# Long-convolution taps tied to the next group, two input buffers, cross products packed with the diagonal ones

**Trace summary.** One profiled execution on the slowest core, in us unless ns is written; L12 is line 12 of the kernel. 1 busy time (PEld: TensorE's weight loads), 2 busy tenths in 40 slices (PEclk: granted clock), 3 DMA queues, 4 the chain that ended last, 5 costly groups with the idle time before them and its releaser, 6 DMA issues.

```text
span 2909.1 us, 34457 instructions
## 1 busy us (share of the span) xinstructions
PE 2869.3 (99%) x12914; PEld 2315.9 (80%) x12914; DVE 1867.6 (64%) x2387; ACT 1310.2 (45%) x1805; POOL 139.5 (5%) x237
## 2 busy tenths in 40 slices
PE   7999999999999999999999999999999999999998
PEld 5888877777778888888888888777777788888887
DVE  5444479999997654444554436889999866554445
ACT  5322256666664434222342224566676534442223
POOL 1000001110001000000000000100100010000000
PEclk9999999999999999999999999999999999999999
DMA  6333233333335433333333333333333463333332
GB/s 194 97 97 95 81 93 100 106 101 96 104 91 180 110 102 94 96 98 96 94 104 99 94 100 95 91 92 90 103 103 96 116 180 92 95 108 95 101 90 84
DMA packets 532024, 301.88 MB, mean 104 GB/s; under 512 B 17039, under 2 KB 521751, under 8 KB 531895
## 3 DMA queue, kind: packets, MB, share of 16 engines
q1 hardware_dynamic: 511888, 261.65, 31.8%
q0 software_dynamic: 17296, 37.29, 4.3%
q10 hardware_dynamic: 2711, 1.21, 0.2%
HBM read 280.54 MB, written 19.53 MB: 103 GB/s over the span
## 4 chain that ended last, share of the span: by engine, by line
PE 83%; ACT 0%; issue 0%; DMA 0%; POOL 0%; DVE 0%; ACTq 0%
PE bank L1270 78%; PE bank L1425 2%; PE bank L1461 1%; PE bank L1401 0%; PE bank L1416 0%; PE bank L1477 0%; PE bank L1469 0%; PE bank L1408 0%; PE bank L1502 0%; DMA LB<-l_image 0%; ACT hhi L800 0%; PE bank L1305 0%; PE bank L1321 0%; POOL RB L401 0%; ACT o_tm L866 0%
## 5 line engine op out<-in xcount | busy, mean ns | idle before, releaser
L1270 PE MATMUL bank<-uhi,whi 128*128 128x512 f32 x1952 | 767.9, 393 | 13.4 <-DVE ulo L938 11.2
L877 DVE TENSOR_TENSOR wlo<-wraw,whi 128x1024 fp32r<-128x1024 f32 x496 | 605.9, 1223 | 266.8 <-ACT whi L505 256.8
L1270 PE MATMUL bank<-hhi,whi 128*128 128x512 f32 x1952 | 767.9, 393 | 2.2 <-ACT tg L710 2.2
L1270 PE MATMUL bank<-ulo,whi 128*128 128x512 f32 x1952 | 761.0, 390 | 0.0
L1270 PE MATMUL bank<-hlo,whi 128*128 128x512 f32 x1952 | 760.7, 390 | 0.0
L1270 PE MATMUL bank<-hhi,wlo 128*128 128x512 f32 x1952 | 760.5, 390 | 0.0
L1270 PE MATMUL bank<-uhi,wlo 128*128 128x512 f32 x1952 | 760.5, 390 | 0.0
L505 ACT ACTIVATE whi<-wraw 128x1024 fp32r<-128x1024 f32 x496 | 521.5, 1054 | 422.6 <-PE bank L1270 405.7
L1270 PEld LDWEIGHTS bank<-uhi,whi 128*128 128x128 f32 x1952 | 367.0, 188 | 101.3 <-issue 11.7
L1270 PEld LDWEIGHTS bank<-hhi,whi 128*128 128x128 f32 x1952 | 366.8, 188 | 89.8 <-issue 11.7
L1270 PEld LDWEIGHTS bank<-uhi,wlo 128*128 128x128 f32 x1952 | 367.0, 188 | 77.4
(11 more groups left out here) (212 smaller groups left out, 1902.3 us busy)
## 6 DMA issues: line engine op xcount, KB each, us to landing
wraw<-in_ffn_w_up SPq DMA_DIRECT2D x179, 512.0 KB, 3.8
wraw<-in_w_in SPq DMA_DIRECT2D x160, 512.0 KB, 4.0
wraw<-in_ffn_w_down SPq DMA_DIRECT2D x64, 512.0 KB, 3.8
wraw<-in_ssd_w_out SPq DMA_DIRECT2D x32, 512.0 KB, 4.4
wraw<-in_ffn_w_down SPq DMA_DIRECT2D x32, 384.0 KB, 3.3
y_spill<-yz POOLq DMA_DIRECT2D x16, 512.0 KB, 3.3
yraw<-y_spill POOLq DMA_DIRECT2D x32, 256.0 KB, 3.9
wraw<-in_conf_w_out SPq DMA_DIRECT2D x16, 512.0 KB, 4.5
```

Source lines behind the costliest of these rows:

```text
L877: v_.tensor_tensor(wlo[:, t % RING, :], wraw[:, t % RING, :], f32(whi[:, t % RING, :]), ALU.subtract).then_inc(lo_ready, 1)
L1270: ins = t_.matmul(out, a[:, slot, w], b[:, at + k, :], start=start and k == 0 and a is whi and b is hi, stop=stop and k == nk - 1 and a is ...
```

**Starting point.**

- time, median of 3 runs: 2915.68 us (2913.25 to 2916.3)
- profiled execution: 2910.87 us, span 2909.1 us
- PE busy: 2869.3 us, 99%
- DVE busy: 1867.6 us, 64%
- ACT busy: 1310.2 us, 45%
- chain that ended last: PE 83%, of it the slabs' line L1270 78%
- granted TensorE clock: 0.996

**Reference program.**

```python
u = _rms_norm(x, mix_norm[i])
proj = u @ w_in[i]
p_glu, p_z, p_xbc, p_dt, p_gate = jnp.split(proj, splits, axis=-1)
# conformer branch: v = a * sigmoid(gate), 31-tap depthwise conv, layer norm, silu, v @ w_out
# ssd branch: 5-tap conv and silu on xbc; per group of 4 heads, in chunks of 128 tokens,
#   both directions: y = sum_s C_t.B_s * exp(sum dt*A) * dt_s * x_s, + x * D;
#   gated group rms norm with z; @ w_out
x = x + (g_a * y_a + g_b * y_b) @ w_o[i]
```

**Patch.** Long convolution: unit g-1 is done wholly in group g, 31 taps in fixed slices, and `vp` has two buffers. Decays: the cross products stand in the same pack as the diagonal ones, in banks 4 and 5, and the first request's masks are all written by ScalarE but in the first group of a layer. The sum of squares moves from the head of slice 1 to the end of slice 0, behind its taps, and its matmul from behind slab 1 to behind slab 0. At the head of a mixer one copy and the loads of the decay images are reordered.

```diff
-        TAPS_AT = [(7, 5, 3, 5, 2, 0, 3, 2)] * (NG - 1) + [(6, 5, 3, 3, 5, 2, 6, 4), (4, 3, 1, 5, 3, 3, 4, 2)]
...
+        TAP_SLICES = [(0, 8), (8, 14), (14, 18), (18, 23), (23, 25), (25, 25), (25, 29), (29, DWK)]
...
 # VectorE, group, slice t
-                    if t == 1 and norm:
-                        dve.wait_ge(gsq, n * 2 + 2)
-                        v_.tensor_tensor(sq[:, 0, :], sq[:, 0, :], sq[:, 1, :], ALU.add).then_inc(gsq_sum, 1)
...
                     if t == 1 and slabs and ssd:
                         dve.wait_ge(slab_done, (s4 * 4) + 2 + RING)
...
-                        need(dve, unit_done, G - VPS + 1)
-                        dve.wait_ge(c_out, max(G - VPS + 1, 0) * 16 + 16)
+                        need(dve, unit_done, G - 1)
+                        dve.wait_ge(c_out, max(G - 1, 0) * 16 + 16)
...
-                    taps = taps_of[g - 1][t] if g else []
+                    taps = range(*TAP_SLICES[t]) if ssd else ()
                     for k in range(max(len(taps), TAPS)):
                         if slabs and t >= 4 and k < TAPS and k != TAPS // 2:
                             conv_tap_of(t - 4, k)
                         if k < len(taps):
-                            unit_tap(*taps[k])
+                            unit_tap(taps[k])
+                    if t == 0 and norm:
+                        dve.wait_ge(gsq, n * 2 + 2)
+                        v_.tensor_tensor(sq[:, 0, :], sq[:, 0, :], sq[:, 1, :], ALU.add).then_inc(gsq_sum, 1)
...
 # TensorE, decays
-                    by_act = 2 if r else 1 if H % NG else 0
+                    by_act = r or H % NG
...
                     for c in range(2):
-                        pe.wait_ge(e_ready, H * EPG + r * EPR + 2 * c + 1)
                         rows = seg_rows(1 - c, c)
-                        t_.matmul(bank[2 + 4 * c][:, :], LB[rows, H % 2, 1, r, :], RB[rows, H % 2, r, :], start=True, stop=True).then_inc(seg_ps, 1)
+                        ins = t_.matmul(bank[4 + c][:, :], LB[rows, H % 2, 1, r, :], RB[rows, H % 2, r, :], start=True, stop=True)
...
 # TensorE, group, slice t
+                        if t == 2 and norm and ssd:
+                            pe.wait_ge(gln, n + 1)
...
-                    if t == 1 and norm:
+                    if t == (0 if ssd else 1) and norm:
                         pe.wait_ge(gsq_sum, n + 1)
                         if ssd:
-                            pe.wait_ge(sc_ready, H * 2 + 1)
-                        t_.matmul(bank[4][:, :], ones[:, :], sq[:, 0, :], start=True, stop=True).then_inc(gst_ps, 1)
+                            pe.wait_ge(*((tg_ready, G + 1) if slabs else (gate_ready, L * 2 * KD + gate + 1)))
+                        t_.matmul(bank[0 if ssd else 4][:, :], ones[:, :], sq[:, 0, :], start=True, stop=True).then_inc(gst_ps, 1)
...
                     if t == 4 and ssd:
-                        seg_cross(1)
-                        if norm:
-                            pe.wait_ge(gln, n + 1)
-                        pe.wait_ge(sc_ready, H * 2 + 2)
+                        pe.wait_ge(e_ready, H * EPG + EPG)
                         y_rows(0)
```

More of the change, by code:

```diff
@@ L1 @@
-import itertools
 from contextlib import ExitStack
@@ L72, in trunk @@
     EPR, EPG = 6, 12
-    VPS = 3
     c_dram = nc.dram_tensor("conv_spill", [2, KD, P, SEQ], F32, kind="Internal").ap()
@@ L177, in trunk @@
             zcur = sb("zcur", [P, 2, T], at=s3)
+            spare = sb("spare", [P, NC, 2, P], at=s3)
             LB = sb("LB", [P, 2, 2, 2, P], F32R, at=s3)
             cacc = sb("cacc", [P, 2, T], at=s3)
-            vp = sb("vp", [P, VPS, 2, SEQ + 2 * HALO], at=s3)
+            vp = sb("vp", [P, 2, 2, SEQ + 2 * HALO], at=s3)
             cwg = sb("cwg", [P, DWK], at=s3)
@@ L219, in trunk @@
             sem(n) for n in "wd_in wd_hi_ready wd_lo_ready dt_ps dt_dve dt_act dtr_ps dtr_ev rt_ps q_hi q_ready d_hi d_lo".split())
-        image_zero, image_set, image_fill, hi_out, lo_out = (
-            sem(n) for n in "image_zero image_set image_fill hi_out lo_out".split())
+        image_zero, image_set, image_fill, qhi_out, qlo_out, dhi_out, dlo_out = (
+            sem(n) for n in "image_zero image_set image_fill qhi_out qlo_out dhi_out dlo_out".split())
         seg_in = [sem(f"seg_in{i}") for i in range(2)]
@@ L258, in masks_by @@
             L, tile = divmod(H, NG)
-            return L * (6 * NG - 2) + 6 * tile + 4 * r
+            return L * (8 * NG - 4) + 8 * tile + 4 * r
         def seg_rows(c, d):
@@ L390, in _, with r_load @@
                 g_.dma_start(stage_rows(row, KD, 0), io[name].rearrange("l (t p) -> t l p", p=P)).then_inc(free, 16)
-            def seg_load(L, g):
+            def r_load(L, g):
                 H = L * NG + g
@@ L398, in seg_load, with l_load, group @@
                     for d in range(2):
-                        rows, kinds = seg_rows(c, d), slice(d * KINDS, (d + 1) * KINDS)
                         pool.sem_inc(pool_passed, 1)
[L401 to L417, removed]
+                        pool.dma_start(f32(RB[seg_rows(c, d), H % 2, :, :]).rearrange("p r w -> p (r w)"),
+                                       r_rows[d * KINDS:(d + 1) * KINDS, g, :, c, :]).then_inc(seg_in[H % 2], 16)
+            def l_load(L, g):
+                H = L * NG + g
+                for c in range(2):
+                    for d in range(2):
+                        pool.sem_inc(pool_passed, 1)
+                        pool.dma_start(f32(LB[seg_rows(c, d), H % 2, :, :, :]).rearrange("p a r i -> p (a r i)"),
+                                       l_rows[d * KINDS:(d + 1) * KINDS, g, :, c, :]).then_inc(seg_in[H % 2], 16)
+            def group(L, g, ssd, norm):
+                G = L * NG + g
+                U, n = G - 1, G - 2
                 if 2 <= g < NG:
-                    seg_load(L, g)
+                    r_load(L, g)
+                    l_load(L, g)
                 if norm:
@@ L423, in group @@
                     pool.dma_start(y_dram[g * 2 - 4:g * 2 - 2].rearrange("k p t -> p k t"), yz[:, :, :]).then_inc(y_out, 16)
-                for u in range(NG):
-                    if g <= NG and done_at[u][0] == g and done_at[u][1] >= 2:
-                        conv_spill(L, u)
+                if ssd:
+                    pool.wait_ge(unit_done, U + 1)
+                    pool.sem_inc(pool_passed, 1)
+                    pool.dma_start(c_dram[:, g - 1:g].rearrange("r o p t -> p (r o) t"),
+                                   vp[:, U % 2, :, HALO:HALO + SEQ]).then_inc(c_out, 16)
             for L in range(DEPTH):
@@ L456, in _ @@
                     pool.sem_inc(pool_passed, 1)
-                    pool.dma_start(r_diag[d * KINDS + 1], by_pair(qlo, d)).then_inc(lo_out, 16)
+                    pool.dma_start(r_diag[d * KINDS + 1], by_pair(qlo, d)).then_inc(qlo_out, 16)
+                if L == 0:
+                    pool.wait_ge(image_set, 16 * 5)
+                pool.wait_ge(qhi_out, L * 32 + 32)
+                pool.wait_ge(qlo_out, L * 32 + 32)
+                r_load(L, 0)
+                r_load(L, 1)
                 pool.wait_ge(d_lo, L * 2 + 2)
@@ L460, in _ @@
                     pool.sem_inc(pool_passed, 1)
[L461 to L468, removed]
+                    pool.dma_start(l_to(3, d), by_chunk(dlo, d)).then_inc(dlo_out, 16)
+                    pool.dma_start(x_to(3, d), x_from(dxlo, d)).then_inc(dlo_out, 16)
+                pool.wait_ge(dhi_out, L * 64 + 64)
+                pool.wait_ge(dlo_out, L * 64 + 64)
+                l_load(L, 0)
+                l_load(L, 1)
                 for g in range(1, NG + 1):
-                    group(L, g, g > 1)
+                    group(L, g, True, g > 1)
                 pool.wait_ge(gated, (L * NG + NG) * NB)
@@ L475, in _ @@
                     if k == 4:
-                        group(L, NG + 1, True)
-                    if k == XT_ - 4:
-                        conv_spill(L, NG - 1)
+                        group(L, NG + 1, False, True)
                     if k == XT_ - 2:
@@ L642, in dt_steps @@
                     for d in range(2):
-                        a_.dma_start(r_diag[d * KINDS], by_pair(qhi, d)).then_inc(hi_out, 16)
+                        a_.dma_start(r_diag[d * KINDS], by_pair(qhi, d)).then_inc(qhi_out, 16)
                 if t == 6:
@@ L649, in dt_steps @@
                     for d in range(2):
-                        a_.dma_start(l_to(2, d), by_chunk(dhi, d)).then_inc(hi_out, 16)
-                        a_.dma_start(x_to(2, d), x_from(dxhi, d)).then_inc(hi_out, 16)
+                        a_.dma_start(l_to(2, d), by_chunk(dhi, d)).then_inc(dhi_out, 16)
+                        a_.dma_start(x_to(2, d), x_from(dxhi, d)).then_inc(dhi_out, 16)
             def group(L, g, slabs, ssd, norm, gate=None):
@@ L682, in decay @@
                     else:
-                        dst, src = M[:, r, e - 4, :, 5 - e, :], bank[2 + 4 * (e - 4)]
+                        dst, src = M[:, r, e - 4, :, 5 - e, :], bank[e]
```

(72 more changed lines are left out.)

**After the run.** New time over old: 1.0295, so slower.

The changed kernel takes 3002.0 us (median of 4 runs, 2997.34 to 3003.13) against 2915.24 us: ratio 1.0295, 95% interval 1.0278 to 1.0313. It is 86.8 us slower; 2977 us, in 2950 to 2996, was forecast.

A forecast was written before the change was run, and what follows sets the result against it. The prediction took TensorE to set the time in the mixer's groups. About 66 us of stalls in 14 groups, less 5 us at the mixer's head, on the kernel before gave 2977 us, 8 times in 10 between 2950 and 2996.

The forecast's parts named there:

- TensorE bounds the groups and VectorE is nearly full: Mixer's groups before: TensorE busy 2869.3 of 2909.1 us; VectorE has about 51.1 us of work in a 54.14 us group.
- four more taps alone fit into this slack: Groups 1 to 7: 31 long taps instead of 27, at 0.66 us each, bring VectorE to 53.8 us a group.
- the order closes a loop: From vp to sq 52.7 us on VectorE, then statistics matmul and slab 1 on TensorE: 59.1 us against 54.1.
- all of it a TensorE stall: Groups 2 to 8 of both layers: the loop's excess, about 5 us a group, is entirely TensorE waiting.
- the statistics matmul, about 1.0 us, and a slab, 5.4 us: TensorE's part of the loop, between sq and VectorE's next vp write: about 1.0 us plus 5.4 us.
- The stall term: Groups 2 to 8 of both layers, 14 times about 5 us, a little less in each first: about 66 us lost.
- this saving: First request's two mask matmuls go to ScalarE in 14 groups, 0.73 us a pair, hidden by the stall.
- The 5 us from the head of the mixer: Mixer's head: the earlier copy and split image loads may return a few us, taken as 5.
- The counter-case: VectorE reaches sq in time; only mask matmuls and head count: about 2900 us. Faster by over 0.2% had chance 0.06.

**Why the direction and the mechanism were right and the size was short.**

The main cause of the slowdown (2915.2 to 3002.0 us) is that TensorE now needs the sum of squares a slab earlier while VectorE still adds it behind slice 0's long-convolution taps, and that VectorE's next write of vp, the long convolution's input, waits in turn for that slab (slab 1). Before, the sum was ready 1.9 us ahead of its matmul (675.30 against 677.17 us); the change moved the matmul ahead by a slab, about 5.4 us, and the sum by one split only, about 1.1 us. The changed kernel with only the sum put ahead of those taps took 2909.4 us against 2912.3 us of the kernel before timed beside it, ratio 0.999 (0.9981 to 1.0). Point by point:

- **That TensorE bounds the groups and VectorE is nearly full: right.** Before, VectorE idled 2.1 us and 0.9 us in a group of 54.14 us.
- **That four more taps alone fit into this slack: right.** The prediction priced them at 0.66 us each, 53.8 us in all. The kernel before with 31 taps in each of groups 1 to 8 and nothing else took 2916.8 us, 1.0016 of the kernel before beside it; a group went to 54.5 us. Here a nearly full VectorE cost little as long as TensorE did not wait for it midway.
- **That the order closes a loop: right, and it costs by itself.** The kernel before with the sum and its matmul moved, and still 27 taps a group, took 2979.4 us, 37.9 us of it in 14 stalls at the statistics matmul. With the taps and the rest of the change the stalls are 67.3 us.
- **The step that failed: that the loss is "all of it a TensorE stall", with "the statistics matmul, about 1.0 us, and a slab, 5.4 us" behind it at the full rate.** Both times were read where TensorE had been running without a gap. Behind a 5.17 us stall the granted clock was at the 1.2 GHz level: the slab's matmuls started 0.42 us apart instead of 0.23 us, and the way from the statistics matmul to the decay matmuls behind slab 1 took 8.85 us against 6.53 us behind the shorter stall of a first group. The difference, 2.2 to 2.5 us in each of 12 groups, is 28 us that the prediction put at nothing. With the stalls filled by extra matmuls the clock stayed at 2.4 GHz and the kernel took 2974.9 us, 27 us less; the loop was then 59.28 us long, where the prediction summed 59.1 us. The Trainium skill says in "TensorE: Matmul & The Clock Gate", part 1 on the clock gate, that throttled is the array's default state and activity releases it; the trace agrees on the activity, with a granted clock of 0.83 in the 20 us around the stall and 1.00 with the stall filled.
- **The stall term, about 66 us: a little too large, though the 67.3 us of stalls look like a hit.** The 66 us were meant as the loss over the old group. In the kernel with the sum first, where ScalarE has taken over the same 28 mask matmuls, TensorE was busy 2856.8 us, 12.5 us less than before; in the changed kernel that freed time is part of the stalls, so that net they cost about 55 us. That this saving would not show in the time was right; with the sum first it went too, into 12.2 us of waiting for ScalarE's tanh at the statistics matmul.
- **The 5 us from the head of the mixer: about right.** TensorE's waits there, 8.2 us before (4.4 for the copied projection, 3.8 at the first decay matmuls), were 1.3 us after.
- **A wait that the prediction put at nothing: 4.3 us in group 8.** In that group of each layer TensorE waits 2.16 us ahead of slab 2 until ScalarE has read the statistics out of bank 0. The clock fell behind this wait as well, about 1.6 us more in each layer. That the reading is what it waits for is inferred from the order in time and the new wait in the diff; no run took it out.

Added up, 55 us of net stalls, 28 + 3 us of slower work and 4 us in group 8, less 7 us at the head, give 83 us of the 86.8 us measured; the rest is not assigned. The forecast's too large stall term hid part of what it left out, so that it missed by 25 us and not by 35.

The counter-case, that VectorE reaches the sum in time, is what the kernel with the sum ahead of the taps does. It was put at about 2900 us, 15 us less than before; at 2909.4 us against 2912.3 us beside it only 3 us came, because of the waits for tanh and in group 8.

**What to carry to other kernels.**

When a hand-over is moved earlier on the engine that sets the time, walk once around the loop that it closes: the work of the other engine from its last wait to the hand-over, plus the first engine's work until it releases that wait; if the sum exceeds the period, the excess is paid in every pass, however small the share of idle time was. Inside one slice the small result that another engine waits for goes ahead of the bulk work: here that one move was worth about 3%. A stall of TensorE is priced with the slower work behind it too: here 28 us on top of 67 us of stalls. A stall counts as loss only as far as the work in the group has not become shorter: of those 67 us about 12 were time freed by work taken off TensorE.

**What was not expected of the hardware.**

The granted clock fell in the middle of a dense kernel. In the changed kernel it fell behind all twelve stalls of 5.1 to 5.2 us, each time after some 50 us or more at the full level, and not behind those of 3.31 and 2.13 us. It also fell behind the 2.16 us wait in group 8 of both layers, about 4.5 us after it had come back: the matmuls start 0.43 us apart from 885.37 us on. In the kernel with the sum ahead of the taps the same wait is as long and the clock held:

```profile
842.37 0.47 PE L1269 MATMUL bank<-uhi,whi 128*128 128x512 f32 x1 [2.16 <-issue]
842.67 0.40 PE L1269 MATMUL bank<-ulo,whi 128*128 128x512 f32 x1
```

With the order alone moved it fell at ten of fourteen stalls, behind one of 2.46 us and not behind one of 3.12 us. With the later stalls filled, the two first groups' stalls stayed, 3.59 us each, and it fell behind one and not behind the other. So the length of the stall alone did not decide here; what did was not tried. Twenty matmuls whose result is thrown away kept the clock up in each of the twelve groups, and the program with 240 matmuls more ran 27 us faster.
